# Streaming-encoder layer on eight cores: mean squares through a 128x128 matrix, sums and layer norm scheduled anew

### What does this kernel compute?

```python
def _rmsnorm(x, g):
    y = x * lax.rsqrt(jnp.mean(x * x, axis=-1, keepdims=True) + EPS)
    return y * g

def _layernorm(x, g, b):
    mu = jnp.mean(x, axis=-1, keepdims=True)
    var = jnp.mean(jnp.square(x - mu), axis=-1, keepdims=True)
    return (x - mu) * lax.rsqrt(var + EPS) * g + b

# one layer, D_MODEL = 1024, D_FF = 2816
sh1, sc1, gt1, sh2, sc2, gt2 = split(silu(c) @ w_ada + b_ada, 6)
h = _rmsnorm(x, norm1_g) * (1 + sc1) + sh1
q, k, v, glu_in, g_a, g_b = split(h @ w_in)
att = sliding_window_attention(q, k, v)            # 16 q heads, 4 kv heads
y_a = att @ w_attn_out
y = depthwise_conv31(glu(glu_in))                  # the conv branch
y_b = swish(_layernorm(y, ln_g, ln_b)) @ w_conv_out
x = x + gt1 * ((sigmoid(g_a) * y_a + sigmoid(g_b) * y_b) @ w_out)
h2 = _rmsnorm(x, norm2_g) * (1 + sc2) + sh2
gate, up = split(h2 @ w_ffn_up, 2)
x = x + gt2 * ((silu(gate) * up) @ w_ffn_down)
y = _rmsnorm(x, final_g)
```

### What was edited?

- A unit's matmul has a 128x128 matrix of 1/1024, so the mean square arrives in PSUM on all partitions; root and reciprocal then run on 384 columns of 128 partitions, and no row goes through DRAM.
- The layer norm's two rows are spread by PE (`pe_spread`) from a matrix of 1/32 and copied out of PSUM by ACT and DVE; its subtraction moves from DVE to POOL; "b" blocks wait for it at their second product only.
- The first x blocks come over the weights' queue, between the weights of the modulation; the projections of pass 0 are reordered.
- The squares of blocks 0 and 1 of pass 1 move from FFN down into FFN up, with their units at up turns 39 and 50; units of the second norm and of the final norm come one turn later; all multiplies are DVE's.

```diff
-UNITS = ([("n1", 0, bi) for bi in (0, HALO, 1, 2)] + [("n2", 0, bi) for bi in range(3)]
-         + [("n1", 1, 0), ("n1", 1, 1), ("nf", 0, 0), ("n1", 1, 2), ("nf", 0, 1), ("nf", 0, 2)]
+UNITS = ([("n1", 0, bi) for bi in (0, 1, 2, HALO)] + [("n2", 0, bi) for bi in range(3)]
+         + [("n1", 1, bi) for bi in range(3)] + [("nf", 0, bi) for bi in range(3)]
@@ projection_order, s == 0
-            order = one("x", 0) + one("x", HALO) + one("mod", 0) + one("mod", 1) + one("u", 0) + one("u", HALO) + one("m", 0) + one("m", HALO)
-            order += one("x", 1) + one("mod", 2) + one("u", 1) + one("m", 1) + one("mod", 3) + one("mods") + one("h", 0)
...
+            order = one("mod", 0) + one("x", 0) + one("u", 0) + one("m", 0) + one("mod", 1) + one("x", 1) + one("mod", 2)
+            order += one("u", 1) + one("m", 1) + one("mod", 3) + one("mods", 0) + one("h", 0, 1)
+            order += q((0, 1), 0) + q((0, 1), 1) + q((2, 3), 0) + q((2, 3), 1)
+            order += one("x", 2, HALO) + one("u", 2, HALO) + one("m", 2, HALO) + one("h", 2, HALO)
+            order += q(range(4, 8), 0) + q(range(4, 8), 1) + q(range(0, 4), 2) + q(range(4, 8), 2) + one("constants", 0)
@@ down_units
-        for bi, first in enumerate((0, 4, 13) if s == 0 else ()):
+        for bi, first in enumerate((0, 4, 14) if s == 0 else ()):
             u = ("n1", 1, bi)
+            if bi == 2:
+                for c in range(8):
+                    add(8 + c // 2, "square", u, c)
+                add(13, "unit", u)
             for c in range(8):
-                add(first + c // 2, "square", u, c)
-            add(first + 5, "unit", u)
-            for c in range(8):
-                add(first + 7 + c // 2, "norm", u, c)
+                add(first + c // 2, "norm", u, c)
@@ out_units
-        at = {9: [("unit", ("n2", s, 0))], 17: [("unit", ("n2", s, 1))], 24: [("unit", ("n2", s, 2))]}
...
+        for bi, turn in enumerate((10, 18, 25)):
+            add(turn, "unit", ("n2", s, bi))
+        for c in range(8):
+            add(11 + c, "norm", ("n2", s, 0), c)
+            add(min(19 + c, 24), "norm", ("n2", s, 1), c)
+            add(26 + c // 2, "norm", ("n2", s, 2), c)
+            if s == 0:
+                add(54 + c, "square", ("n1", 1, 0), c)
+                add(64 + c, "square", ("n1", 1, 1), c)
+        if s == 0:
+            add(63, "unit", ("n1", 1, 0))
+            add(74, "unit", ("n1", 1, 1))
@@ pe_unit
-        w = self.width(u) // 4
-        for r in range(4):
-            m = nc.tensor.matmul(ps[32 * r:32 * r + 32, 0:w], lhsT=self.onesf[:, :], rhs=self.sums(u)[:, w * r:w * r + w], start=True, stop=True,
-                                 tile_position=(0, 32 * r))
+        w = self.width(u)
+        m = nc.tensor.matmul(ps[:, 0:w], lhsT=self.meanf[:, :], rhs=self.sums(u), start=True, stop=True)
@@ new
+    def pe_spread(self, s, w):
+        pe.wait_ge(self.sig("dve_ln"), ("lnc", s, w))
+        for g in range(4):
+            ps = self.claim(4 + g, ("row", s, w, g), self.sig(("act_ln", "dve_ln")[w]))
+            rows = slice(32 * g, 32 * g + 32)
+            m = nc.tensor.matmul(ps[:, 0:LN_W], lhsT=self.pickf[rows, :], rhs=self.lnc[rows, w, :], start=True, stop=True, tile_position=(32 * g, 0))
@@ gated_sequence
-        order += [("stat", 0, 0), ("squares", 1, 0), ("a", 1, 1), ("stat", 1, 0), ("moments", 0, 0), ("a", 1, 2), ("roots", 0, 0)]
+        order += [("stat", 0, 0), ("squares", 1, 0), ("a", 1, 1), ("stat", 1, 0), ("moments", 0, 0), ("a", 1, 2), ("spread", 0, 0)]
+        order += [("a", 2, 0), ("spread", 1, 0), ("a", 2, 1), ("a", 2, 2)]
@@ pe_gated_block
-        if which == "b":
-            pe.wait_ge(self.sig("act_mix"), ("ln", s, 7, 2))
-
-        held = (which, c) == ("a", 1) and bi > 0
+        held = which == "a" and (1, 1) <= (c, bi) < (3, 0)
-            ps = self.claim(self.ring(0, 6 if held else 8), key, self.sig(by))
+            if (which, part) == ("b", "out"):
+                pe.wait_ge(self.sig("act_mix"), ("ln", s, 7, 2))
+            ps = self.claim(self.ring(0, 4 if held else 8), key, self.sig(by))
@@ act_root
-        i = nc.scalar.activation(out=self.cst[k][:, 0:w], in_=self.bank(u)[:, 0:w], func=AF.Sqrt, scale=1.0 / D, bias=self.epsT[:, 0:1])
+        i = nc.scalar.activation(out=self.rrow[self.ring_of(u)][:, 0:w], in_=self.bank(u)[:, 0:w], func=AF.Sqrt, bias=self.epsT[:, 0:1], scale=1.0)
@@ dve_inverse -> dve_root
-        x = self.cst[self.ring_of(u)][:, 0:self.width(u) // 4]
+        x = self.rrow[self.ring_of(u)][:, 0:self.width(u)]
         i = self.nc.vector.reciprocal(out=x, in_=x)
@@ dve_ln (the subtraction is now in pool_ln, on POOL)
-        i = nc.vector.tensor_tensor(out=t, in0=self.uT[:, c, n0:n1], in1=self.lnrow[:, 0, n0:n1], op=ALU.subtract)
@@ gpsimd_program
-        for i in range(3):
-            self.load(0, f"ada{i}")
+        self.load(0, "ada0")
+        self.first_x(0)
+        self.load(0, "ada1")
+        self.first_x(1)
+        self.load(0, "ada2")
+        self.load_after(0, "ada0")
+        self.load_after(0, "ada1")
+        self.first_x(2)
+        self.first_x(HALO)
         nc.gpsimd.dma_start(out=self.identb[:, :], in_=self.ident_d).then_inc(d.sem, d.count(0, 16))
-        for i in range(4):
-            self.load_after(0, f"ada{i}")
+        self.load_after(0, "ada2")
+        self.load_after(0, "ada3")
@@ sp_row (taken out)
-        row = self.rows_d[k:k + 1, 0:4 * w]
-        self.fetch(row.rearrange("o (r q) -> (o r) q", r=4), self.cst[k][0:128:32, 0:w], "row_stored", u)
-        sp.wait_ge(self.sig("row_stored"), u)
-        self.fetch(self.rrow[k][:, 0:4 * w], row.to_broadcast([128, 4 * w]), f"row_landed{k}", u)
@@ sp_moments (taken out)
-        self.fetch(self.moments_d.rearrange("w (r q) -> r w q", r=4), self.lnc[0:128:32, :, :], "ln_stored", s)
-        sp.wait_ge(self.sig("ln_stored"), s)
-        self.fetch(self.lnrow, self.moments_d.unsqueeze(0).to_broadcast([128, 2, NQ]), "ln_landed", s)
```

More of the change, by code:

```diff
@@ L270, in allocate @@
         self.rrow = [cut(124520 + 1536 * i, [384], F32) for i in range(2)]
-        self.cst = [cut(127592 + 384 * i, [96], F32) for i in range(2)]
     def weight_order(self):
@@ L421, in down_units @@
         add = lambda turn, *what: at.setdefault(turn, []).append(what)
-        for bi, first in enumerate((0, 4, 13) if s == 0 else ()):
+        for bi, first in enumerate((0, 4, 14) if s == 0 else ()):
             u = ("n1", 1, bi)
+            if bi == 2:
+                for c in range(8):
+                    add(8 + c // 2, "square", u, c)
+                add(13, "unit", u)
             for c in range(8):
-                add(first + c // 2, "square", u, c)
-            add(first + 5, "unit", u)
+                add(first + c // 2, "norm", u, c)
+        for bi in range(2):
+            add(17 + 4 * bi, "unit", ("nf", s, bi))
             for c in range(8):
-                add(first + 7 + c // 2, "norm", u, c)
-        for bi in range(2):
-            add(16 + 4 * bi, "unit", ("nf", s, bi))
-            for c in range(8):
-                add(17 + 4 * bi + c // 4, "final", ("nf", s, bi), c)
+                add(18 + 4 * bi + c // 4, "final", ("nf", s, bi), c)
         return at
@@ L439, in out_units @@
     def out_units(self, s):
-        at = {9: [("unit", ("n2", s, 0))], 17: [("unit", ("n2", s, 1))], 24: [("unit", ("n2", s, 2))]}
[L443 to L446, removed]
+        at = {}
+        add = lambda turn, *what: at.setdefault(turn, []).append(what)
+        for bi, turn in enumerate((10, 18, 25)):
[10 more added lines that the diff above has]
+            add(74, "unit", ("n1", 1, 1))
         return at
@@ L488, in before, with next_landed @@
         return UNITS[n] if n >= 0 else None
-    def mult_by(self, u, c):
-        return "pool" if u[0] == "n2" and c % 4 == 3 else "dve"
+    def next_landed(self, u, c):
+        return f"x1n_landed{u[2]}" if u[2] < 2 else f"x1n_landed{2 + c // 2}"
     def tensor_program(self):
@@ L730, in gated_sequence @@
             for c in range(8):
-                if (which, c) not in (("a", 0), ("a", 1)):
+                if (which, c) not in (("a", 0), ("a", 1), ("a", 2)):
                     order += [(which, c, bi) for bi in range(3)]
@@ L746, in pe_gated @@
                 self.pe_stat(s, c)
-            elif kind in ("squares", "moments", "roots"):
+            elif kind == "spread":
+                self.pe_spread(s, c)
+            elif kind in ("squares", "moments"):
                 pass
@@ L800, in pe_ffn_up @@
                 if what == "unit":
-                    self.pe_unit(u, self.ring(6, 2))
+                    self.pe_unit(u, self.ring(6, 2) if turn < 2 else self.ring(0, 8))
             if s == 0 and self.up_order()[turn] in ((5, 1, 2), (6, 1, 2)):
@@ L871, in act_square @@
             out = self.sums(u)
-            if u in SUMMED and SUMMED.index(u) >= 2:
+            if u[0] == "nf":
```

(129 more changed lines are left out.)

84 lines of the change are left out of this document (29 added, 55 removed).

### What does the profiler show before the change?

The page is one execution under the profiler, slowest core; times in us unless marked ns, Lnnn a source line. Parts: engine busy times, 40 slices in busy tenths (PEclk is TensorE's granted clock), DMA queues, the critical chain, the costliest instruction groups (busy, mean ns, idle before and its releaser), DMA issues.

```text
span 1467.1 us, 27956 instructions; the slowest of 8 cores (1428.5 to 1467.1 us)
## 1 busy us (share of the span) xinstructions
PE 1278.5 (87%) x9765; PEld 738.0 (50%) x9784; DVE 617.8 (42%) x1802; ACT 508.3 (35%) x1288; POOL 341.4 (23%) x405
## 2 busy tenths in 40 slices
PE   1058999997999799999978799999999779999994
PEld 0035444554555356666544455555555446666652
DVE  1245677736412542222237267774632452222125
ACT  1022676634212541111442147763431452111111
POOL 1100444510133500000533024442023530000121
PEclk9999999998888789999999899999999889999998
DMA  9643564559663244454243744444833134344223
GB/s 195 104 103 61 104 112 99 95 95 241 105 115 58 40 135 88 80 106 91 48 109 115 135 97 105 100 101 95 223 63 58 35 69 87 59 75 91 41 46 140
DMA packets 36336, 143.71 MB, mean 98 GB/s; under 512 B 9940, under 2 KB 14564, under 8 KB 24292
## 3 DMA queue, kind: packets, MB, share of 16 engines
q0 software_dynamic: 13472, 83.65, 33.1%
q1 hardware_dynamic: 22728, 58.29, 14.3%
HBM read 194.18 MB, written 11.41 MB: 140 GB/s over the span
## 4 chain that ended last, share of the span: by engine, by line
PE 66%; DMA 15%; DVE 8%; issue 4%; ACT 4%; POOL 1%; SPq 1%; DVEq 0%; ACTq 0%; POOLq 0%
PE psum_all L816 21%; PE psum_all L770 15%; PE psum_all L687 7%; PE psum_all L836 7%; DMA arena<-rows 5%; PE psum_all L554 4%; DMA rows<-arena 4%; PE psum_all L700 3%; DMA arena<-xh 2%; PE psum_all L788 2%; DMA wsl<-wg 2%; PE psum_all L628 2%; PE psum_all L644 1%; PE psum_all L561 1%; DVE hT L1225 1%
## 5 line engine op out<-in xcount | busy, mean ns | idle before, releaser
L816 PE MATMUL psum_all<-hT,wsl 128*128 128x384 bf16 x2112 | 350.4, 330 | 5.3 <-ACT arena L1112 5.3
L816 PEld LDWEIGHTS psum_all<-hT,wsl 128*128 128x128 bf16 x2112 | 208.0, 99 | 146.4 <-issue 12.3
L1595 DVE TENSOR_TENSOR arena<-psum_all,arena 128x384 bf16<-128x384 f32 x132 | 73.1, 558 | 253.2 <-PE psum_all L816 234.8
L836 PE MATMUL psum_all<-arena,wsl 128*128 128x384 bf16 x1056 | 174.2, 328 | 0.0
L770 PE MATMUL psum_all<-hT,wsl 128*128 128x384 bf16 x768 | 152.1, 345 | 11.5 <-DVE arena L1555 7.5
L324 POOL DMA_DIRECT2D wsl<-wg x68 | 37.7, 555 | 520.2 <-PE psum_all L816 218.8
L973 ACT ACTIVATE arena<-arena 128x193 f32<-128x193 f32 x288 | 127.6, 446 | 80.5 <-DVE arena L1369 80.4
L770 PE MATMUL psum_all<-arena,wsl 128*128 128x384 bf16 x768 | 151.7, 344 | 2.8 <-DVE arena L1555 2.8
L1112 ACT ACTIVATE arena<-psum_all 128x384 bf16<-128x384 f32 x132 | 64.0, 489 | 243.6 <-PE psum_all L816 241.6
L1764 POOL TENSOR_TENSOR arena<-arena 128x384 f32<-128x384 f32 x105 | 103.0, 986 | 176.7 <-ACT arena L881 174.8
L1707 POOL TENSOR_TENSOR arena<-arena 128x768 bf16<-128x768 f32 (+3 forms) x88 | 109.9, 1256 | 146.9 <-DVE arena L1376 129.4
(11 more groups left out here) (108 smaller groups left out, 1237.2 us busy)
## 6 DMA issues: line engine op xcount, KB each, us to landing
wsl<-wg POOLq DMA_DIRECT2D x67, 1024.0 KB, 10.5
arena<-xt SPq DMA_DIRECT2D x12, 1536.0 KB, 18.6
wsl<-wd POOLq DMA_DIRECT2D x8, 1408.0 KB, 11.4
yt<-arena SPq DMA_DIRECT2D x4, 1536.0 KB, 5.6
arena<-arena SPq DMA_DIRECT2D x64, 78.2 KB, 2.1
arena<-arena SPq DMA_DIRECT2D x64, 78.2 KB, 2.1
arena<-arena SPq DMA_DIRECT2D x64, 78.1 KB, 2.6
arena<-arena SPq DMA_DIRECT2D x64, 78.1 KB, 3.0
```

Source lines behind the costliest of these rows:

```text
L816: m = nc.tensor.matmul(ps[:, 0:384], lhsT=v[:, kc, c0:c0 + 128], rhs=self.hT[:, kc, n0:n1], start=(kc == 0), stop=(kc == 7))
L836: m = nc.tensor.matmul(bank[turn][:, 0:384], lhsT=v[:, kc, c0:c0 + 128], rhs=self.actT[:, 11 * kh + kc, n0:n1], start=(kh == 0 and kc == 0 ...
L1595: i = nc.vector.tensor_tensor(out=self.actT[:, 2 * gi + fc, n0:n1], in0=self.bank(key)[:, 0:384], in1=self.sgs[turn % 2], op=ALU.mult)
```

### How fast was the old version?

| | |
|---|---|
| three runs, us | 1456.0, 1454.22, 1550.69 (median 1456.0) |
| profiled execution, us | 1468.74 (span of its slowest core 1467.1) |
| PE busy | 1278.5 us, 87% |
| DVE, ACT, POOL busy | 617.8, 508.3, 341.4 us |
| chain that ended last | PE 66%, DMA 15%, DVE 8%, issue 4%, ACT 4% |
| DMA arena<-rows, rows<-arena in that chain | 5%, 4% |
| spans of the cores, us | 1428.5 to 1467.1 |
| mean granted TensorE clock of the cores | 0.951 to 0.973 |

### What happened to the run time?

The kernel now needs 4.1% less time.

| | before | after |
|---|---|---|
| time, us (median) | 1465.9 (four runs) | 1395.5 (four runs, 1394.4 to 1396.3) |
| ratio, 95% interval | | 0.959 (0.957 to 0.961) |
| profiled execution: time, span of its slowest core, us | 1468.7, 1467.1 | 1394.4, 1392.7 |
| PE, DVE, ACT, POOL busy, us | 1278.5, 617.8, 508.3, 341.4 | 1279.7, 640.8, 521.0, 372.6 |
| spans of the cores, us | 1428.5 to 1467.1 | 1367.2 to 1392.7 |

In some executions the cores of one die get a lower clock and take longer, and the ratios leave these executions out; the kernel before takes 1450 to 1462 us in the others, so the change brings 60 us. PE is busy as long as before; the time went out of its idle stretches. These are lines of the page after; the first is busy time and instructions of PE, then come the chain that ended last by engine, and by line.

A forecast was written before the change was run, and what follows sets the result against it. Where the change acts, PE was taken as bound by waits, not its own work. Gains of 20 + 18 + 10 + 6 + 4 = 58 us gave 1398 us; a little for the clock made it 1402 us, range 1378 to 1430.

The forecast's parts named there:

- The prologue: Up to the first projection: x in order of use and no row start it near 62 us, not 86.7; 20 us kept.
- Between the passes: Three windows from 713 to 824 us: pass 1's squares, units and multiplies done earlier remove nearly all PE idle; 18 us.
- Second norms: PE idles 12.7 us in pass 0, 15 in pass 1; a turn more and no row save about 10.
- Layer norm: Its DRAM trip (5.0 and 9.4 us) costs PE one 7.5 us wait in pass 1; 6 us gained.
- Tail: At the end, a 384-column reciprocal of 2.6 us against about 6 us from reciprocal to landing; about 4 us gained.
- The clock: Denser PE work may lower the clock, seen at 0.81 from 475 to 534 us; a little time added.
- The route to no gain: x on weights' queue delays weights, held banks and POOL's subtraction stall gated stage: 1440 us; within 2% 0.06, slower 0.02.

### Why the prediction came out right in its total, and where its steps missed

**The cause.** What made the kernel faster is that no RMS norm's row goes through DRAM any more. With the mean matrix alone in the kernel before, nothing else changed, the time was 1397.9 us against 1457.0 (ratio 0.958); with all of the change but rows in DRAM it was not faster than before (ratio 1.004, 1.000 to 1.008). The prediction of 1402 us (1378 to 1430) held the measured 1395.5 us, but it shared its 58 us out among order, early squares and rows, and gave the rows the small part. The total is in part luck: the stretches that it priced gained 69 us on core 6, 11 more than forecast, and the attention stage, which it did not price, lost 12 at a lower clock.

**The prologue: 20 us forecast, 21 measured on core 6, out of two terms that both missed.** The forecast let 7.5 MB land by 44 us, laid the first projection at 62 us, 25 us earlier than before, and gave 5 us back in the projections. Measured were 36 us earlier and 15 us given back. The load was judged well, as the last modulation weights landed at 41.8 us; what was mis-sized is what follows it, 7.7 us instead of 18. In the kernel before the bound was not the load of x but a chain: DVE is in order, it waited for two rows until 59.3 us, and only then added up block 1, whose row cost 12.7 us more. The matrix alone, with x loaded over SP's queue as before, brought the first projection from 85.8 to 59.2 us; putting x back on SP's queue in the changed kernel moved it from 49.5 to 63.2. The Trainium skill, in DMA: Bandwidth & Descriptors, section Issuing engines are not separate DMA queues, says that transfers issued from different engines run on the same 16 DMA engines and interleave. The trace agrees: with the rows put back, the store of one took 7.4 and its load 11.1 us on SP's queue among the loads of POOL's queue, and 1.6 and 3.0 us when those were nearly quiet.

Of the 15 us given back, PE was idle for 12.5 us against 6.0 before, 7.0 of them in one wait for the sums of block 2 and the halo, which are placed behind eight q blocks; and it was busy for 61.0 us against 52.0, at a granted clock of 0.84 against 1.00. That mean has 0.50 (1.2 GHz) in it from 69 to 72 us, after PE had stood still, and 0.81 from about 81 us on.

**Between the passes: 18 forecast, 26.7 measured on core 6 (16 to 28 over the cores).** The idle time was read rightly, but the forecast gave its end to the squares done earlier. With the rows gone and the squares left in FFN down, core 6 still gained 19 of the 27 us; the early squares are worth the other 8. What held PE up was the row under load: with the rows put back into the changed kernel, a trip of 4.6 us on quiet DMA engines took 21.7 us while loads for the next pass were in flight, and DVE's copies out of PSUM stood behind it. And the forecast counted idle time alone: 18.4 us of idle went, and some 8 us more came off PE's own work. Before, PE ran at 0.50 of its clock after it had stood still for some 8 us, and after the change it had 1.00 throughout the stretch.

**Second norms: forecast 10, measured 11** (both output projections, 84.2 to 73.0 us on core 6). Here the order counts: with the matrix alone they still took 82.2 us, and with the changed order and rows in DRAM 79.3, so neither gives half of it without the other.

**Layer norm: forecast 6, measured 5, in the other pass.** The forecast took from the trace a wait of 7.5 us of PE and placed it in pass 1. It lies in the gated stage of pass 0; the longest in that of pass 1 was 2.8 us on the same core. On core 6 pass 0's gated stage went from 154.5 to 147.4 us, and pass 1's grew from 141.4 to 143.4. That the layer norm's own path brought the gain in pass 0 was not tried alone.

**Tail: forecast 4, measured 5** (behind the last FFN matmul, 19.8 to 15.0 us). It rested on a wide reciprocal of 2.6 us; it took 2.56.

**The clock: forecast 4 us, measured 17 to 20.** The term was taken from a mean clock of 0.81 in a window at the second norm of pass 0 on core 4 of the kernel before, read as the price of dense work. That mean was of three levels: 0.81 while PE was busy, 0.50 after it had stood still, and 1.00 at the end. The price of the change lay elsewhere. In its two profiled executions cores 0, 1, 6 and 7 were granted 0.81 of the full 2.4 GHz, flat, from about 90 to 240 us, and attention and GLU took 156.6 us on core 6 instead of 144. Seven of eight executions had cores at the mean clock of 0.96 that goes with this, the slowest core always among them, and took 1394 us or more; the eighth took 1377.7 us. So, by that one execution, the rest of the change earns some 20 us over the matrix alone, and the clock takes 17 to 20 of them back. The Trainium skill, in TensorE: Matmul & The Clock Gate, section Seeing it yourself, tells of a third state beside the gate's two, a peak-current limit at 13/16 (81.2%). The granted 0.81 agrees; that it takes the whole die, as the page has it, does not, since cores 0 and 1 had it while cores 2 and 3 had 1.00. Why one execution escapes, why the change with its squares put back into FFN down had no such cores in four executions, and the change with x put back on SP's queue had them in one of four, is open.

**The route to no gain did not come.** It had x on the weights' queue delaying weights, and held banks stalling the gated stage, for 1440 us. The gated stage of pass 0 got shorter, and without x on the weights' queue the first projection was later. Of the stall there is a trace in the gated stage of pass 1, 2 us longer on core 6.

### What carries over to other kernels?

Price a transfer by what else the DMA engines carry when it is issued: the same row cost 4.6 us in a quiet stretch and up to 21.7 us under weight loads. Where an in-order engine waits for such a row, add all that stands behind it in its program; a matmul with a full mean matrix (1.6 us for 384 columns) leaves the value on all partitions, and a root of 0.6 and a reciprocal of 2.6 us finish it without a trip. To learn which part of a large change pays, build the one part alone and all but that part: the two answers here were 59 us and nothing. And set the clock of each core beside every time: here it hid 20 us of the change's gain, and two parts that earn 4 and 14 us, by the one execution without the low clock, looked as if they cost something.

### What did the runs show of the hardware?

The 0.81 fell on pairs of cores: 0 with 1 and 6 with 7 in both profiled executions of the changed kernel, and by the mean clocks 2 with 3 and 4 with 5 in another. On core 6 it held flat for some 150 us, in which PE was busy 148 of 150 us; core 2 had 1.00 with PE busy 145 of 150 us in the same window. The attention stage grew from 143.8 us (core 2) to 156.6 us (core 6), 9%, with 154.4 us of PE busy against 138.6.
